# Token norms of two MLPs and of the keys: square sums spread by a ones matrix, inverse root by logarithm and exponential

### What is the reference?

```python
def rms_norm(x, g):
    y = xf * lax.rsqrt(jnp.mean(xf * xf, axis=-1, keepdims=True) + RMS_EPS)
    return (y * g)
...
def squared_relu_mlp(xn, w1, w2):
    return jnp.square(jax.nn.relu(xn @ w1)) @ w2
...
for layer in range(2):
    xn = rms_norm(x, norm_mix[layer])
    if layer == 0:
        y = short_conv_mixer(xn)                  # then, once: k, v, logf = shared_kv(x after layer 0)
    else:
        y = forget_attention(xn @ w_q, k, v, logf) @ w_o
    x = x + y
    x = x + squared_relu_mlp(rms_norm(x, norm_mlp[layer]), w1, w2)
```

### What was edited?

The column sums, their root, their reciprocal and the transposes go. A matmul with a 128x128 matrix of ones now sums the squares and spreads the sums over the partitions in one step (`column_sums`, which the head norms already used). ScalarE then takes the logarithm of each group out of PSUM and one exponential with scale -0.5 over all of `R`. The TensorE work of the MLP norms moves from the end of the first unit and chunks 4 and 6 of the second unit to chunks 1 and 3 of the second; that of the keys' norm from chunks 1, 4 and 6 to 2 and 4. The place in ScalarE's program where `R` is filled stays the same. A norm uses three turns of the PSUM banks, not four; the table of logarithm and exponential is loaded ahead of the first MLP, not at the keys.

```diff
-AX_F = AX_ST[1] + 1 + G
+AX_F = AX_ST[1] + G
 AX_ST[2] = AX_F + G
-AX_K = AX_ST[2] + 1 + G
+AX_K = AX_ST[2] + G
...
-        def rms_columns(s):
-
-            n = AX_ST[s]
-            pe.wait_ge(ssq_lo, s)
-            pe.wait_ge(aux_read, n - 1)
-            for t in range(NT):
-                tok, rows = sides(t)
-                for x, stop in ((T1R, False), (T2R, True)):
-                    mm = pe.matmul(PS[0:rows, 6 + n % 2, 2 * t:2 * t + 2], x[:, tok:tok + rows], ones[:, 0:2],
-                                   start=not stop, stop=stop)
-            mm.then_inc(aux_done, 1)
-
-        def rms_column_root(s):
-
-            n = AX_ST[s]
-            act.wait_ge(aux_done, n + 1)
-            sums = PS[:, 6 + n % 2, 0:2 * NT].rearrange("p (t x) -> p t x", x=2)[:, :, 0]
-            act.activation(TRI2[:, 0:NT - 1], sums[:, 0:NT - 1], ACT.Sqrt, scale=1.0 / D, bias=epst[:, 0:1])\
-               .then_inc(t_root, 1)
-            act.wait_ge(pad_zero, 1)
-            act.activation(TRI2[0:LAST, NT - 1:NT], sums[0:LAST, NT - 1:NT], ACT.Sqrt, scale=1.0 / D,
-                           bias=epst[0:LAST, 0:1]).then_inc(aux_read, 1)
-
-        def rms_column_inverse(s):
-
-            dve.wait_ge(t_root, s + 1)
-            dve.wait_ge(aux_read, AX_ST[s] + 1)
-            dve.reciprocal(TRI2[:, 0:NT - 1], TRI2[:, 0:NT - 1]).then_inc(t_inv, 1)
-            dve.reciprocal(TRI2[0:LAST, NT - 1:NT], TRI2[0:LAST, NT - 1:NT]).then_inc(t_inv, 1)
+        def norm_sums(s, groups):
+
+            return lambda: column_sums(AX_ST[s], ones, lambda: pe.wait_ge(ssq_lo, s), None, groups)
+
+        def norm_inverse(s):
+
+            for g in range(G):
+                n = AX_ST[s] + g
+                act.wait_ge(aux_done, n + 1)
+                act.activation(R[:, g * GW:(g + 1) * GW], PS[:, 6 + n % 2, 0:GW], ACT.Ln, scale=1.0 / D,
+                               bias=epst[:, 0:1]).then_inc(aux_read, 1)
+            act.wait_ge(aux_read, AX_ST[s] + G)
+            act.activation(R[:, :], R[:, :], ACT.Exp, scale=-0.5).then_inc(r_ready, 1)
...
+            act.preload_act_table_set("natural_log_exp_and_others")
...
-                rms_column_root(s)
...
-                rms_rows(AX_ST[s] + 1)
+                norm_inverse(s)
...
-            rms_column_root(2)
-            act.preload_act_table_set("natural_log_exp_and_others")
-            rms_rows(AX_ST[2] + 1)
+            norm_inverse(2)
...
-            dve.memset(TRI2[:, NT - 1:NT], 0.0).then_inc(pad_zero, 1)
...
-                    dve.wait_ge(aux_read, AX_ST[F_NORM[l]] + 1 + G)
-                    dve.wait_ge(t_ssq, NT + 2 + 2 * l)
+                    dve.wait_ge(r_ready, F_NORM[l])
...
-                rms_column_inverse(s)
...
-                    rms_column_inverse(2)
-                    dve.wait_ge(aux_read, AX_ST[2] + 1 + G)
-                    dve.wait_ge(t_ssq, NT + 3)
+                    dve.wait_ge(r_ready, 2)
...
-                def turn(groups):
-                    def f():
-                        pe.wait_ge(t_inv, 2 * s)
-                        turn_rms(AX_ST[s] + 1, TRI2, groups)
-                    return f
-
                 unit(U_F[l], ready=x_ready(F_SPLIT[l]))
-                rms_columns(s)
-                unit(U_F[l] + 1, mid={4: turn((0, 1)), 6: turn((2,))})
+                unit(U_F[l] + 1, mid={1: norm_sums(s, (0, 1)), 3: norm_sums(s, (2,))})
...
-            def key_norm_columns():
...
-            unit(U_K + 1, mid={1: key_norm_columns, 4: key_norm_rows((0, 1)), 6: key_norm_rows((2,))})
+            unit(U_K + 1, mid={2: norm_sums(2, (0, 1)), 4: norm_sums(2, (2,))})
```

More of the change, by code:

```diff
@@ L159 @@
 AX_ST[3] = AX_Q + 3 * KC
-AX_Y = AX_ST[3] + 1 + G
+AX_Y = AX_ST[3] + G
 HEADS = NH
@@ L311, in trunk @@
         NMR, o = place("row_max", [P, 2, NT], F32R, offset=o)
-        TRI2, _ = place("token_rms_inv2", [P, NT], offset=o)
         NMX, o = place("max_parts", [P, NT - 1, 3], offset=o)
@@ L481, in trunk @@
         ssq_hi, ssq_lo, rms_ready = sem("ssq_hi"), sem("ssq_lo"), sem("rms_ready")
-        t_ssq, t_root, t_inv = sem("t_ssq"), sem("t_root"), sem("t_inv")
+        t_ssq, t_root, r_ready = sem("t_ssq"), sem("t_root"), sem("r_ready")
         xo_hi, xo_lo, xo_sum, xo_f32 = sem("xo_hi"), sem("xo_lo"), sem("xo_sum"), sem("xo_f32")
@@ L807, in product @@
             elif n == 3:
-                pe.wait_ge(aux_read, AX_ST[F_NORM[l]] + 1 + G)
+                pe.wait_ge(aux_read, AX_ST[F_NORM[l]] + G)
             else:
@@ L1383, in d_queries_hi @@
             if b == 0:
-                act.wait_ge(pad_zero, 1 + 2)
+                act.wait_ge(pad_zero, 2)
             act.activation(CSH[:, :], CS[:, b], ACT.Copy, scale=-1.0 / SCALE).then_inc(qc_hi, 1)
@@ L2987, in mlp @@
                 dve.wait_ge(unit_read, U_F[l])
-                if l:
-                    dve.memset(R[:, TOK:T], 1.0).then_inc(t_ssq, 1)
-                else:
+                if not l:
                     dve.wait_ge(conv_stored, 32)
```

### What does the profiler show before the change?

The page is one execution under the profiler, slowest core; times in us unless marked ns, Lnnn a source line. Parts: engine busy times, 40 slices in busy tenths (PEclk is TensorE's granted clock), DMA queues, the critical chain, the costliest instruction groups (busy, mean ns, idle before and its releaser), DMA issues. The chain is left out here.

```text
span 2517.1 us, 45832 instructions
## 1 busy us (share of the span) xinstructions
PE 2496.6 (99%) x18268; PEld 2462.9 (98%) x18268; DVE 1818.8 (72%) x2467; ACT 1049.5 (42%) x1494; POOL 24.1 (1%) x48
## 2 busy tenths in 40 slices
PE   8999999999999999999999999999999999999999
PEld 8999999999999999999999999988999999999999
DVE  6434437766678998964445798988786666899987
ACT  4111124333343333355335787776653333333333
POOL 0000000000000000000000100010000000000000
PEclk9999999999999999999999999999999999999999
DMA  4111110333353313015424566645323333443112
GB/s 131 42 42 50 42 43 26 128 103 104 104 181 133 104 69 103 18 52 170 129 81 128 148 145 167 153 127 183 96 80 103 103 103 104 178 138 126 64 52 70
DMA packets 249037, 259.41 MB, mean 103 GB/s; under 512 B 18144, under 2 KB 184192, under 8 KB 248898
## 3 DMA queue, kind: packets, MB, share of 16 engines
q1 hardware_dynamic: 229510, 248.26, 31.8%
q10 hardware_dynamic: 19388, 9.20, 1.3%
HBM read 193.86 MB, written 63.42 MB: 102 GB/s over the span
## 5 line engine op out<-in xcount | busy, mean ns | idle before, releaser
L872 PE MATMUL ps<-h_op,w_op 128*128 128x268 f32 x4912 | 614.2, 286 | 0.2
L872 PEld LDWEIGHTS ps<-h_op,w_op 128*128 128x128 f32 x4912 | 609.6, 188 | 0.6 <-DVE w_op L912 0.6
L605 PE MATMUL ps<-x_hi,w_hi 128*128 128x358 f32 x1248 | 279.9, 330 | 2.0 <-DVE w_lo L589 1.7
L605 PE MATMUL ps<-x_hi,w_lo 128*128 128x358 f32 x1248 | 275.5, 327 | 0.0
L605 PE MATMUL ps<-x_lo,w_hi 128*128 128x358 f32 x1248 | 275.0, 326 | 0.0
L589 DVE TENSOR_TENSOR w_lo<-w_raw,w_hi 128x1024 fp32r<-128x1024 f32 x76 | 92.8, 1222 | 250.8 <-ACT w_hi L581 250.8
L883 ACT ACTIVATE w_op<-w_op_f 128x2048 fp32r<-128x2048 f32 (+1 forms) x54 | 97.6, 1808 | 381.6 <-PE ps L872 361.5
L605 PEld LDWEIGHTS ps<-x_hi,w_hi 128*128 128x128 f32 x1248 | 213.3, 189 | 5.0 <-DVE w_lo L589 2.2
L605 PEld LDWEIGHTS ps<-x_lo,w_hi 128*128 128x128 f32 x1248 | 215.8, 189 | 0.0
L605 PEld LDWEIGHTS ps<-x_hi,w_lo 128*128 128x128 f32 x1248 | 215.6, 189 | 0.0
L1069 DVE TENSOR_TENSOR t<-ps,t 128x536 f32<-128x536 f32 x180 | 128.7, 715 | 119.3 <-PE ps L817 110.4
(11 more groups left out here) (377 smaller groups left out, 5165.6 us busy)
## 6 DMA issues: line engine op xcount, KB each, us to landing
raw_a<-in_mlp_w SPq DMA_DIRECT2D x120, 256.0 KB, 3.1
h_op_f<-h_rows SPq DMA_DIRECT2D x24, 1072.0 KB, 6.6
w_op_f<-in_mlp_w SPq DMA_DIRECT2D x24, 1024.0 KB, 7.5
h_rows<-t SPq DMA_DIRECT2D x90, 268.0 KB, 2.1
w_raw<-in_conv_w_in SPq DMA_DIRECT2D x24, 512.0 KB, 3.8
w_raw<-in_w_kv SPq DMA_DIRECT2D x16, 512.0 KB, 4.8
w_raw<-in_w_o SPq DMA_DIRECT2D x16, 512.0 KB, 3.8
k_page<-in_cache_k SPq DMA_DIRECT2D x16, 512.0 KB, 4.6
```

The lines of the kernel that those rows point to most:

```text
L605: mm = pe.matmul(PS[:, bank(s, g), 0:GW], w[:, s, k], x[:, k, g * GW:(g + 1) * GW], start=(at == 0 and n == 0), stop=(at == KC - 1 and n = ...
L872: mm = pe.matmul(PS[:, 2 * p + g, 0:QW], w[:, k, P * m:P * m + P], x[:, k, QW * g:QW * g + QW], start=(k == 0 and j == 0), stop=(k == tile ...
```

### How fast was the old version?

| quantity | value |
|---|---|
| median time of 3 runs | 2520.35 us (2518.38 to 2520.36) |
| span of the profiled execution | 2517.1 us |
| PE busy, share of the span | 2496.6 us, 99% |
| DVE busy | 1818.8 us, 72% |
| ACT busy | 1049.5 us, 42% |
| PE idle for DVE's `t_r` (L3115) at the head sums L656 | 0.6 us, once |
| PE idle for DVE's `s_lo` (L779) in the MLP products L817 | 0.7 us, twice |

### Faster or slower?

Change in run time: +0.17%.

The changed kernel took 2523.06 us (median of 18 runs, 2521.27 to 2526.12); the kernel before took 2519.14 us beside it (18 runs, 2518.06 to 2520.36). The ratio is 1.0017 (95% interval 1.001 to 1.0024): 3.9 us slower.

A forecast was written before the change was run, and what follows sets the result against it. TensorE, busy for 99% of the span, was taken as the bound. Terms: -6.3 us of work, -0.6 and up to -0.6 us of old waits, +8.3 us of new waits, so about +1 us: 2521.3 us, range 2515.8 to 2525.0.

The forecast's parts named there:

- The wait: Both MLP norms: TensorE waits for ScalarE to free the third group's bank, about 5 us in the first, 3 to 4 in the second.
- The price of a wait: Both MLP norms: new waits cost +8.3 us by their length; no term for slower matmuls afterwards.
- The likeliest case: Whole kernel: time changes by no more than 0.2%, chance 0.84.
- The work saved: Three norms: six matmuls replace column sums and transposes on TensorE, saving some 2 us each, 6 us in all.
- The keys: Keys' norm: some 2 us of work saved, the 0.6 us wait for head squares gone, no bank wait.
- The strongest way to slower: MLPs: late second squared-ReLU product delays operand cuts, starving next products some 2 us per MLP, 2526 us; slower by over 0.2%: 0.07.
- If the bank were free: MLP norms: bank free in time after all, so the 7 us saved would show as 2513.5 us.
- VectorE has room: Whole kernel: VectorE and ScalarE have room beside TensorE; no size given.

### Why was the prediction nearly right, and which term was too small?

**The main cause.** The kernel became 3.9 us slower because the two MLP norms made TensorE wait 8.1 us in all for ScalarE to free a PSUM bank, and because the matmuls after each wait ran at half clock, which cost 3.3 us more; that outweighed some 6 us of saved TensorE work and the waits that went. With the logarithms of the first two groups moved ahead of eight copies in ScalarE's program, and nothing else altered, the kernel took 2515.06 us, not 2523.06: 0.15% less than before instead of 0.17% more.

**The wait: right in place, reason and size.** The prediction said that the third group's sums would find their bank occupied, for about 5 us in the first MLP and 3 to 4 us in the second, since ScalarE's place for reading the first group had not moved. The profile after shows 4.76 and 3.36 us. The reading that found it was of two schedules together: when TensorE comes to the bank, by the chunk in which the sums now stand, and when ScalarE's program, taken in order, comes to the read.

**The price of a wait: too small.** This is the term that was mis-sized. The sum counted "+8.3 us of new waits" and let TensorE go on at full speed behind them. The 47 matmuls from the resumption to the first MLP product took 9.38 us in both MLPs (422.85 to 432.23 and 1849.10 to 1858.48), where two sums (0.33 us) and five chunks of 1.48 us make 7.73: 1.65 us lost each time, 3.3 us in all, with a granted clock of 0.50 in the slow stretches. For the first MLP the parts close: 4.93 us from the due time of the sums to their start, plus 1.65, less 1.89 of TensorE work saved (14.72 us before, against eight chunks of 1.48 us and 0.99 us for six sums), give 4.69 us, and the first product started 19.41 - 14.72 = 4.69 us later in its stretch. The forecast of about +1 us with these 3.3 us added would have been +4.3; measured were +3.9.

**What was luck.** The sum gave about +1 us where +3.9 us were measured. The forecast time of 2521.3 us was only 1.8 us low because it started from 2520.35 us for the kernel before, 1.2 us above what that kernel took beside the changed one. The likeliest case, a change within 0.2%, held by little: the ratio is 1.0017, its 95% interval reaches 1.0024. The sum also left out the new wait of 1.1 us at the query heads, so that the closeness of +4.3 to +3.9 is in part chance.

**The work saved: nearly right.** The prediction put it at some 2 us per norm; in the first MLP it was 1.89 us.

**The keys: right.** The prediction put some 2 us of saved work and 0.6 us of an old wait there, and no wait for the bank. The wait went, and the kernel with the new norm at the keys alone took 2516.18 us, 2.55 us less than before.

**The strongest way to slower: its first half came.** The prediction named a late second squared-ReLU product that would starve the next products of their operands, some 2 us per MLP, giving 2526 us (its own terms add up to 2525.3). VectorE did stand still for 3.10 us ahead of that product in the first MLP and 3.06 us in the second, but the list of waits has no TensorE wait for the operand cuts after the change.

**If the bank were free: too hopeful.** The prediction said that VectorE has room, and that with the bank free "the 7 us saved would show as 2513.5 us." With the logarithms moved and the bank free the time was 2515.06 us, a gain of 3.7 us on the 2518.73 us beside it, of which the keys alone give 2.55. In the first MLP VectorE had no room even before the change. TensorE's second product there has to wait for VectorE's second squared-ReLU product, to which VectorE came without a pause. It ended at 430.39 us before and at 430.30 us with the bank free, and each time TensorE went on 0.1 us later. TensorE was busy for 99% of the span and yet could not become faster there. In the second MLP the second product came 1.47 us sooner after the start of its stretch, and a new wait of 1.38 us at the query heads took back part of the gain.

### What carries over to other kernels?

When producer work moves earlier, the consumer that frees its buffer must move with it: compare the new time of the third use of a ring of two with the time at which the reader, in its program order, gets to the first. A stall of a TensorE that is otherwise never idle is not paid by its length alone; look at the granted clock behind it. And before work saved on the busiest engine is counted as time, look how far the next engine's chain is behind it.

### What did the runs show of the hardware?

The granted clock of TensorE fell to one half after idle times of 4.76, 3.36, 3.26 and 1.78 us, and stayed full after 1.85, 1.20 and 0.38 us. So two waits of nearly the same length ended differently, and the runs do not show what tells them apart. The fall need not come with the wait: after the 3.26 us the clock still read 1.00 for the first 0.9 us of resumed work, and for the first 0.4 us after the 3.36 and the 1.78 us. Each fall cost the same, 1.65 us: after the wait of 1.78 us the way to the first product took 6.42 us (422.77 to 429.19), where 0.33 us for the two sums and three chunks of 1.48 us make 4.77; after that of 3.26 us it took 7.90 us (422.89 to 430.79), where four chunks make 6.25. In these stretches the engine was fully busy before the wait and resumed fully busy.
